# A mixture-of-experts block on one core: experts taken in an order computed on the chip

**Profiler page.** How to read it: one execution, slowest core, us unless ns; L and a number is a source line. 1 busy time by engine, 2 the same in 40 slices (tenths; PEclk the granted TensorE clock), 3 DMA queues, 4 the chain that set the end, 5 groups by cost and what they waited for, 6 DMA issues and landing times.

```text
span 1248.2 us, 28051 instructions
## 1 busy us (share of the span) xinstructions
PE 1055.7 (85%) x11069; PEld 524.6 (42%) x11070; DVE 309.1 (25%) x862; ACT 185.3 (15%) x403; POOL 109.3 (9%) x217
## 2 busy tenths in 40 slices
PE   3999999999996666668999999976669699969996
PEld 1777876645442222223444444432224244424443
DVE  0266445445221111111222222211112122212223
ACT  2331124424110000001111111100001011101112
POOL 7020002030100000000000000000000001000000
PEclk9899999998997887887999999997789799989998
DMA  9942136898999999999999969999999999999665
GB/s 367 408 166 90 68 137 226 335 387 297 428 426 427 426 427 429 425 427 429 428 427 428 426 276 427 423 427 428 428 427 425 428 428 429 425 428 428 258 272 216
DMA packets 49521, 455.85 MB, mean 365 GB/s; under 512 B 4790, under 2 KB 5916, under 8 KB 17104
## 3 DMA queue, kind: packets, MB, share of 16 engines
q1 hardware_dynamic: 43152, 417.91, 80.6%
q10 hardware_dynamic: 4960, 33.09, 6.4%
q0 software_dynamic: 1376, 4.38, 1.1%
HBM read 454.29 MB, written 1.07 MB: 365 GB/s over the span
## 4 chain that ended last, share of the span: by engine, by line
PE 54%; DMA 17%; SPq 15%; DVE 8%; issue 2%; another core or an unknown queue 1%; ACT 1%; ACTq 0%; DVEq 0%
PE bank L2017 21%; DMA raw<-in_w_gate_up 11%; PE bank L2031 10%; SPq L409 8%; PE bank L1582 7%; SPq L421 4%; DMA dn<-in_w_down 4%; PE bank L1989 3%; SPq L425 3%; PE bank L1908 2%; PE bank L2040 2%; DVE aT L1478 1%; DMA raw<-in_w_in 1%; DVE gated L1463 1%
## 5 line engine op out<-in xcount | busy, mean ns | idle before, releaser
L2017 PE MATMUL bank<-raw,xT 128*32 128x512 f32 x1600 | 214.6, 683 | 89.8 <-DMA raw<-in_w_gate_up 82.4
L2017 PE MATMUL bank<-odd,xT 128*32 128x512 f32 x1664 | 206.1, 644 | 48.0 <-DMA odd<-in_w_gate_up 48.0
L1463 DVE TENSOR_TENSOR gated<-bank,bias_i 128x256 f32<-128x256 f32 x51 | 21.6, 424 | 612.9 <-PE bank L2040 612.9
L2017 PEld LDWEIGHTS bank<-raw,xT 128*32 128x32 f32 x1600 | 55.6, 119 | 232.3 <-issue 132.0
L938 ACT ACTIVATE evg<-bank 128x512 f32<-128x512 f32 x51 | 30.5, 597 | 708.8 <-PE bank L2017 708.8
L2017 PEld LDWEIGHTS bank<-odd,xT 128*32 128x32 f32 x1664 | 57.9, 115 | 180.3 <-issue 117.2
L661 POOL TENSOR_TENSOR gatehot<-onehot,gates 128x128 f32<-128x128 f32 x102 | 54.9, 557 | 896.8 <-PE bank L2005 859.8
L2031 PE MATMUL bank<-raw,aT 128*32 128x256 f32 x2016 | 118.7, 380 | 7.7 <-DVE aT L1478 7.5
L1582 PE MATMUL bank<-hT,raw 128*128 128x256 f32 (+1 forms) x496 | 113.8, 388 | 2.2 <-DMA raw<-in_w_in 2.2
L1582 PEld LDWEIGHTS bank<-hT,raw 128*128 128x128 f32 (+1 forms) x496 | 93.2, 190 | 19.8 <-issue 3.0
L2031 PEld LDWEIGHTS bank<-raw,aT 128*32 128x32 f32 x2016 | 64.4, 110 | 55.2 <-issue 17.1
(11 more groups left out here) (411 smaller groups left out, 834.7 us busy)
## 6 DMA issues: line engine op xcount, KB each, us to landing
raw<-in_w_gate_up SPq DMA_DIRECT2D x64, 2048.0 KB, 33.8
odd<-in_w_gate_up SPq DMA_DIRECT2D x61, 2048.0 KB, 44.3
dn<-in_w_down SPq DMA_DIRECT2D x16, 2048.0 KB, 42.8
raw<-in_w_down ACTq DMA_DIRECT2D x31, 1024.0 KB, 11.4
raw<-in_w_down SPq DMA_DIRECT2D x15, 2048.0 KB, 39.4
raw<-in_w_down SPq DMA_DIRECT2D x19, 1024.0 KB, 39.1
dn<-in_w_down SPq DMA_DIRECT2D x16, 1024.0 KB, 42.1
raw<-in_w_in SPq DMA_DIRECT2D x7, 2048.0 KB, 17.0
```

What stands on the lines that cost most here:

```text
L1463: body.step("gate", tt(gated[:, :, :, :], turned[:, :, 0:2, :], bias_i[:, :, 0:2].unsqueeze(3).to_broadcast([P, 4, 2, CAP]), ALU.add))
L2017: g = mm(bank[5][j * CAP:(j + 1) * CAP, :], xT[:, u % 2, u // 2, :], gu_slab(u, p)[:, j * NC:(j + 1) * NC], start=u == 0, stop=u == KT - 1)
```

**Old kernel.**

| what | value |
|---|---|
| time, median of 3 runs (lowest, highest) | 1252.61 us (1247.39, 1253.58) |
| profiled execution, its own time | 1249.92 us |
| span of that execution | 1248.2 us |
| TensorE matmul busy | 1055.7 us, 85% |
| VectorE busy | 309.1 us, 25% |
| HBM traffic in steady stretches of the expert stage | 425 to 429 GB/s |
| HBM traffic, mean from 290 us to the end | 403 GB/s |
| items (gate/up and down passes) | 51 |
| gate/up of one item to that of the next, no wait for weights | 14.2 us (1179.49 to 1193.69) |
| chain that ended last: PE, DMA, SyncE's queue, VectorE | 54%, 17%, 15%, 8% |

**Reference program.**

```python
logits = (ht @ w_router).astype(jnp.float32) + b_router.astype(jnp.float32)
top_val, top_idx = lax.top_k(logits, TOP_K)
gates = jax.nn.softmax(top_val, axis=-1)
...
def expert_block(args):
    xblk, e = args
    gu = xblk @ w_gate_up[e] + b_gate_up[e]
    gate = jnp.minimum(gu[:, :D_EXPERT], SWIGLU_LIMIT)
    up = jnp.clip(gu[:, D_EXPERT:], -SWIGLU_LIMIT, SWIGLU_LIMIT)
    act = gate * jax.nn.sigmoid(SWIGLU_ALPHA * gate) * (up + 1)
    return act @ w_down[e] + b_down[e]
...
y = yb.reshape(cap, D) * buf_gate[:, None].astype(yb.dtype)
out = jax.ops.segment_sum(y, buf_tok, num_segments=T + 1)[:T]
```

**Patch.** VectorE computes an order of the experts from their block counts (`nblk`). Experts 0, 1 and 2 keep the first three places. The other 29 are ranked by block count by comparing all pairs of keys (`versus`, 32 x 32), and are given seats: the upper 14 take every second place, the lower 15 the places around them, so the order begins 0, 1, 2, rank 14, rank 0, rank 15, rank 1, and ends with rank 13 and rank 28. A second pairwise comparison, weighted by the block counts, gives the first item of each expert; the expert of each item (`items`) and the expert of each place (`order`) are found by comparisons, a reduction and a transpose on VectorE, where before a small matmul on TensorE was used. SyncE and ScalarE read `order` for the address of a transfer. The first and last items of the first three places are written early; the other tables are complete when `items_ready` reaches 7, for which VectorE, GpSimd and ScalarE wait before their first item, TensorE before the third place, and SyncE before the down weights of the third.

```diff
-            sp.wait_ge(S("items_ready"), 3)
+            sp.wait_ge(S("items_ready"), 2)
...
+            def expert_at(n):
+                return sp.value_load(order[0:1, n], min_val=0, max_val=NE - 1)
...
-            next_gu(1, before, 0)
+            next_gu(2, before, 0)
+            sp.wait_ge(S("items_ready"), TABLES)
             with sp.Fori(1, NE // 2 - 1) as q:
                 for p in range(2):
...
+                    next_dn(expert_at(bass.ds(n, 1)), before, p)
...
+                    next_gu(expert_at(bass.ds(n + 1, 1)), before, 1 - p)
...
-            pool.wait_ge(S("items_ready"), 4)
+            pool.wait_ge(S("items_ready"), TABLES)
...
+                act_e.wait_ge(S("items_ready"), TABLES)
+                following = act_e.value_load(order[0:1, e], min_val=0, max_val=NE - 1)
                 act_e.wait_ge(S("dn_mm"), 4 * after)
-                load_dn(act_e, e + 1, 3, 0)
+                load_dn(act_e, following, 3, 0)
...
+            step(stt(key[:, :], nblk[:, :], float(NE), slots[:, :], ALU.mult, ALU.add))
+            step(ts(key[:, 0:3], slots[:, 0:3], -1.0, -float(NE * NE), ALU.mult, ALU.add))
...
             take_xT(0)
...
+            step(tt(versus[:, :, :], key[:, :].unsqueeze(1).to_broadcast([P, NE, NE]),
+                    key[:, :].unsqueeze(2).to_broadcast([P, NE, NE]), ALU.is_gt))
+            step(v.tensor_reduce(rank[:, :], versus[:, :, :], AX.X, ALU.add))
+            step(ts(seat[:, :], rank[:, :], 13.5, -29.0, ALU.is_ge, ALU.mult))
+            step(stt(seat[:, :], rank[:, :], 2.0, seat[:, :], ALU.mult, ALU.add))
+            step(ts(seat[:, 0:3], slots[:, 0:3], -5.0, None, ALU.add))
+            step(tt(versus[:, :, :], seat[:, :].unsqueeze(1).to_broadcast([P, NE, NE]),
+                    seat[:, :].unsqueeze(2).to_broadcast([P, NE, NE]), ALU.is_lt))
+            step(tt(versus[:, :, :], versus[:, :, :], nblk[:, :].unsqueeze(1).to_broadcast([P, NE, NE]), ALU.mult))
+            step(v.tensor_reduce(rank[:, :], versus[:, :, :], AX.X, ALU.add))
...
-            dve.wait_ge(S("items_ready"), 4)
+            dve.wait_ge(S("items_ready"), TABLES)
...
-            pe.wait_ge(S("sel_ready"), 3)
-            mm(bank[2][0:1, 3 * P:4 * P], isum[:, 0:1], ident[:, :], start=True, stop=True).then_inc(S("rank_mm"), 1)
...
+            pe.wait_ge(S("items_ready"), TABLES)
             with pe.Fori(1, NE // 2) as q:
```

More of the change, by code:

```diff
@@ L45 @@
 MAXB = T // CAP
+TABLES = 7
 KSTEPS = 4
@@ L140, in build @@
         gate2q = moe("gate2q", [P, NQ])
+        sort = Region(base + 18 * SLOT + 2048)
+        key = sort("key", [P, NE])
+        rank = sort("rank", [P, NE])
+        seat = sort("seat", [P, NE])
+        spans = sort("spans", [P, 2, NE])
+        hits = sort("hits", [P, 3, NE])
+        sort = Region(base + 17 * SLOT)
+        versus = place("versus", [P, NE, NE], BF16, sort.at)[0]
+        until = sort("until", [P, 3, NE])
+        column = sort("column", [P, 3, NE])
+        row = sort("row", [P, 3, NE])
         assert moe.at <= base + 19 * SLOT
@@ L149, in build @@
         ones = moe("ones", [P, P])
+        order = place("order", [1, NE], I32, moe.at)[0]
         hsum = moe("hsum", [P, CAP])
@@ L278, in build @@
         stri = rt("stri", [P, P])
-        iota_p = rt("iota_p", [P, 1])
-        icmp = rt("icmp", [P, NE])
+        item_of = rt("item_of", [P, 3])
+        seat_of = rt("seat_of", [P, 1])
+        found = rt("found", [P, 5])
         biasT = at_slot(16, "biasT", [P, NE, 4, 4])
         xtmp = at_slot(15, "xtmp", [P, NC])
-        isum = rt("isum", [P, 1])
         ss2 = rt("ss2", [P, 4])
@@ L511, in next_gu @@
                     sp.wait_ge(*gu_done(before, 2 * v + 1))
-                    load_gu(sp, e + 1, v, p)
+                    load_gu(sp, e, v, p)
+            def expert_at(n):
+                return sp.value_load(order[0:1, n], min_val=0, max_val=NE - 1)
             def next_dn(e, before, p):
@@ L521, in _ @@
             before = sp.value_load(last_item[0:1, 0:1], min_val=0, max_val=NI)
-            next_gu(1, before, 0)
+            next_gu(2, before, 0)
+            sp.wait_ge(S("items_ready"), TABLES)
             with sp.Fori(1, NE // 2 - 1) as q:
                 for p in range(2):
[L525 to L529, removed]
+                    n = 2 * q + p
+                    before = sp.value_load(last_item[0:1, bass.ds(n - 2, 1)], min_val=0, max_val=NI)
+                    next_dn(expert_at(bass.ds(n, 1)), before, p)
+                    before = sp.value_load(last_item[0:1, bass.ds(n - 1, 1)], min_val=0, max_val=NI)
+                    next_gu(expert_at(bass.ds(n + 1, 1)), before, 1 - p)
             before = sp.value_load(last_item[0:1, NE - 4:NE - 3], min_val=0, max_val=NI)
-            next_dn(NE - 2, before, 0)
+            next_dn(expert_at(slice(NE - 2, NE - 1)), before, 0)
             before = sp.value_load(last_item[0:1, NE - 3:NE - 2], min_val=0, max_val=NI)
-            next_gu(NE - 2, before, 1)
-            next_dn(NE - 1, before, 1)
+            e = expert_at(slice(NE - 1, NE))
+            next_gu(e, before, 1)
+            next_dn(e, before, 1)
             before = sp.value_load(last_item[0:1, NE - 2:NE - 1], min_val=0, max_val=NI)
@@ L650, in _ @@
             keep(stri[:, :], [[1, P]], -1, -1)
-            g.iota(iota_p[:, :], pattern=[[0, 1]], base=-1, channel_multiplier=1,
-                   allow_small_or_imprecise_dtypes=True).then_inc(S("consts"), 1)
+            for q in range(CT):
+                rows = slice(q * CAP, (q + 1) * CAP)
+                step(g.iota(item_of[rows, :], pattern=[[CAP, 3]], base=-1, channel_multiplier=1,
+                            allow_small_or_imprecise_dtypes=True))
+                step(g.iota(seat_of[rows, :], pattern=[[0, 1]], base=-4, channel_multiplier=1,
+                            allow_small_or_imprecise_dtypes=True))
+            g.memset(found[:, :], 0.0).then_inc(S("consts"), 1)
             def weigh(i):
@@ L977, in _ @@
             act_e.wait_ge(S("init_mm"), 1)
-            act_e.wait_ge(S("items_ready"), 4)
+            act_e.wait_ge(S("items_ready"), 1)
+            act_e.wait_ge(S("items_ready"), TABLES)
             a.activation(sig[:, 0, 0, 0:1], ident[:, 0:1], ACT.Silu)
@@ L986, in _ @@
                         item(i)
-                    last_slab(e, after)
+                    last_slab(bass.ds(e + 1, 1), after)
             after = act_e.value_load(first_item[0:1, NE - 2:NE - 1], min_val=1, max_val=NI)
@@ L994, in _ @@
                 if p == 0:
-                    last_slab(NE - 2, after)
+                    last_slab(slice(NE - 1, NE), after)
             a.activation(spare[:, :], ident[:, 0:1], ACT.Sqrt)
@@ L1392, in _ @@
             step(ts(nblk[:, :], nblk[:, :], -ROUND, None, ALU.add))
[L1393 to L1396, removed]
+            step(v.tensor_tensor_scan(ends[:, 1:4], ones[:, 0:3], nblk[:, 0:3], 0.0, ALU.mult, ALU.add))
+            v.tensor_copy(first_item[:, 0:4], ends[0:1, 0:4]).then_inc(S("items_ready"), 1)
+            ts(last_item[:, 0:3], ends[0:1, 1:4], -1.0, None, ALU.add).then_inc(S("items_ready"), 1)
+            v.tensor_copy(spans[:, 0, :], slots[:, :])
+            step(stt(key[:, :], nblk[:, :], float(NE), slots[:, :], ALU.mult, ALU.add))
+            step(ts(key[:, 0:3], slots[:, 0:3], -1.0, -float(NE * NE), ALU.mult, ALU.add))
             def take_xT(i):
@@ L1406, in _ @@
             take_xT(0)
[L1407 to L1410, removed]
-            step(stt(pos[:, :, :], pos[:, :, :], 1.0, sel[:, :, :], ALU.add, ALU.mult))
@@ L1412, in _ @@
-            dve.wait_ge(S("rank_mm"), 3)
-            v.tensor_copy(items[:, :], bank[2][0:1, 3 * P:3 * P + NI + 3]).then_inc(S("items_ready"), 1)
+            step(tt(versus[:, :, :], key[:, :].unsqueeze(1).to_broadcast([P, NE, NE]),
[3 more added lines that the diff above has]
+            step(stt(seat[:, :], rank[:, :], 2.0, seat[:, :], ALU.mult, ALU.add))
@@ new lines, in _ @@
+            step(ts(seat[:, 0:3], slots[:, 0:3], -5.0, None, ALU.add))
[3 more added lines that the diff above has]
+            step(v.tensor_reduce(rank[:, :], versus[:, :, :], AX.X, ALU.add))
+            tt(spans[:, 1, :], rank[:, :], nblk[:, :], ALU.add)
@@ new lines, in _ @@
+            step(stt(pos[:, :, :], rank[:, :].unsqueeze(1).to_broadcast([P, TT, NE]), float(CAP), ranks, ALU.mult, ALU.add))
+            tt(hits[:, :, :], item_of[:, :].unsqueeze(2).to_broadcast([P, 3, NE]),
+               rank[:, :].unsqueeze(1).to_broadcast([P, 3, NE]), ALU.is_ge)
+            step(tt(until[:, :, :], item_of[:, :].unsqueeze(2).to_broadcast([P, 3, NE]),
+                    spans[:, 1:2, :].to_broadcast([P, 3, NE]), ALU.is_lt))
+            step(tt(hits[:, :, :], hits[:, :, :], until[:, :, :], ALU.mult))
@@ new lines, in _ @@
+            tt(until[:, :, :], hits[:, :, :], slots[:, :].unsqueeze(1).to_broadcast([P, 3, NE]), ALU.mult)
+            step(stt(pos[:, :, :], pos[:, :, :], 1.0, sel[:, :, :], ALU.add, ALU.mult))
```

(14 more changed lines are left out.)

**Forecast.** The prediction took the weight stream to bound the kernel from 305 us on. It summed 10 us (first stop) + 8 (end) - 5 (table) to 13 us gained, giving 1240 us, range 1226 to 1256 us.

**Outcome.** The kernel now needs 0.61% less time.

The changed kernel takes 1242.71 us (median of 8 runs, 1239.35 to 1244.21) against 1249.83 us before (8 runs): a ratio of 0.9939, 95% interval 0.992 to 0.9958, a gain of 7.1 us. The profiled execution has a span of 1237.4 us; it is the shortest of its 8 runs, 3.4 us under their median.

A forecast was written before the change was run, and what follows sets the result against it.

The forecast's parts named there:

- three terms (10 + 8 - 5) and one zero: Stop near 725 us gone, 10 us gained; end 8 us shorter; table at the start costs 5 us; 22 us stop unchanged.
- bound by the weight stream: From 305 us on, one expert's 12.58 MB take 29.4 us at 428 GB/s, while a block costs TensorE 14.2 us.
- The first stop: Near 725 us, after a run of two- and three-block experts; with a small one between large ones it goes, 10 us gained.
- The five-block expert's stop: From about 1173.5 to 1195.5 us before; the expert moves to fifth place and the 22 us stay, only earlier.
- The table costs 5 us: At the start, table ready near 313 instead of 303.37 us; first block waits some 7 us, about 2 hidden, 5 lost.
- The end gains 8 us: After the last weights land, with one small expert last, the tail shrinks from 23 to about 15 us.
- The way to end slower: Start costs the full 10 us, further four-block experts stop the stream about 8 us each, end wins nothing: 1262 us; slower 0.11.

**Why the prediction was right in direction and high in gain.**

The main cause of the measured gain: alternating large and small experts removes the stop of the weight stream near 725 us, worth 11.2 us of lost stream time, because a one-block expert gives TensorE the time to catch up that a three-block one took: a pair of the two took TensorE 58.6 us, and the stream needs 58.8 us for its weights. The number that shows it: with the experts in their old order and only the five-block expert moved forward, the kernel took 1250.22 us and kept a stop of 7.4 us; with alternation it took 1242.71 us and had no such stop. So at least 7.4 of the 11.2 us are alternation's own. The other effects nearly cancel: the shorter end, which moving the five-block expert alone gives as well, is worth 5.0 us, the table takes 6.4 us, and the five-block expert's stop grew by 1.4 us. With the table and the old order the kernel took 1256.78 us, 7.4 us more than before the change.

The forecast was 1240 us, a gain of 13 us, from three terms (10 + 8 - 5) and one zero. The 1242.71 us are inside the range given, 1226 to 1256 us; the gain by the medians is 7.1 us, just over half of the one forecast. That the time came within 3 us of the 1240 us is partly luck: the 13 us were taken off the median of three runs before, 1252.61 us, where eight runs gave 1249.83 us, so the base was 2.8 us too high while the gain was 5.9 us too large. Step by step:

- That the kernel is bound by the weight stream, and that a microsecond in which the stream stops is a microsecond of the end: held. The lost stream time and the end, summed over the four places, give 8.4 us; the two spans from the first gate/up pass on differ by 8.5 us.
- The first stop goes, 10 us: it went, 11.2 us.
- The five-block expert's stop stays, 22 us, only earlier: it stayed, 25.1 us after and 23.7 us before, measured the same way. With two sets of buffers the stream went on for 24 to 26 us behind the start of this expert's first down pass, less than the 29 us of one further expert, while the last of the five blocks started about 45 us behind it (44.5 us before, 46.5 us after). Those are about three blocks of 14.2 us and not the four that the forecast named, but its 22 us did not come from that count. In every order that was run this expert stopped the stream, for 23.7 to 27.5 us.
- The table costs 5 us: right in mechanism, a little small. The stop measured 6.4 us. The table came 9.5 us later in relation to the first gate/up pass, about the ten that the forecast had, though its working was loose: 0.69 us for 512 elements make 6.9 us for five passes over 1024, not 6, and they took 1.22 us each, 6.1 us. The first block was late by 8.6 us and not by 7: TensorE waited 6.65 us, and its matmuls behind the wait ran slower. Of that the stream did not feel 2.2 us, as forecast. That the table's length makes it was shown by lengthening it: with 6.1 us more work on VectorE the stop was 6.1 us longer and the kernel took 1250.06 us.
- The end gains 8 us: this is the term that was mis-sized most; it gained 5.0 us. The forecast let the last weights of before land by 1225 us, counting one expert's 12.58 MB from the issue at 1195.46 us. The DMA windows show the stream busy until about 1230.5 us: the last quarter of the down matrix has one buffer for all experts, so the one of expert 30 was issued only at 1208.09 us and that of expert 31 at 1223.50 us, after the down pass of the expert ahead of each, and the final gain was loaded as well. The end was thus 17.7 us and not 23. After the change it is 12.7 us, less than the 15 us forecast.
- The way to end slower, by four-block experts that stop the stream: these inputs have none. Besides the five-block expert there are three of three blocks; all others have one or two.

So of the 4.6 us between the forecast 13 and the 8.4 of the profiled pair, 3 come from the end, 1.4 from the start and 1.4 from the five-block expert's stop, against 1.2 gained on the first stop. The 7.1 us of the medians cannot be split in the same way: they hold the stretch before the experts too, and the start of the experts differs by up to 6.3 us between the profiled executions of kernels that are equal up to there.

That only the sum of the work matters is refuted by the run with the experts in falling order of size: the same 51 blocks, the same bytes and the same table took 1291.17 us, because after the five-block expert each three-block expert adds 14 us of stop while TensorE is late, and one-block experts at the end cannot give back what the stream has lost.

**What to carry to other kernels.**

Where a stream of equal loads feeds work of unequal length through two buffer sets, lay out for each piece when its buffer is released against when the stream has run out of buffers; only runs in which the work falls behind by more than the slack cost time, and interleaving long and short pieces removes those, but not the stop of a single piece that is longer than the slack. Put the computation of such an order where nothing waits for it: here the table is on the path and gives back 6.4 us of what the order earns. Let each engine wait only for the entries that it needs: here 3.3 us of the delay are work that starts only behind the whole table. What splitting that wait would save was not tried. To size an end, list every transfer that is still to come, also the late ones with a buffer of their own.

**What the runs showed of the hardware.**

Waiting for the table cost TensorE more than the wait: the first block came 8.6 us later, the wait itself was 6.65 us. Windows of after around it:

```profile
308.00:314.00 6.00, 0.00 (x0) 0.00 (x0) 2.98 (x16) 2.08 (x3) 0.76 (x2) 0.85 1.00 429
314.00:320.00 6.00, 5.46 (x40) 2.81 (x40) 2.82 (x10) 0.80 (x2) 0.51 (x2) 0.58 1.01 434
```

Nothing ran on TensorE from 308 to 314 us, and in the next 6 us the mean granted clock was 0.58, most of it at the lower of the two levels (1.2 and 2.4 GHz). The gather right behind the wait took 1.93 us (314.54 us in the timeline of after); the same 16 matmuls before the change, in the timeline of before, took 1.05 us, right behind the first gate/up pass and with no idle stretch ahead:

```profile
309.97 1.05 PE L1989 MATMUL bank<-h,onehot 128*32 128x256 f32 x16
```

The Trainium skill, "TensorE: Matmul & The Clock Gate", What's actually happening, says that the throttled state is the default and that activity releases it; the trace agrees, with the fall after the idle stretch and a granted clock of 1.00 again from 320 us on. At the end of the kernel, where TensorE follows the stream, the same fall did not move the time: from 1205 to 1215 us it was busy for 6.00 of 10 us at a granted clock of 0.50, while the stream ran at 433 GB/s. Of the gate/up pass there three quarters took 3.64 us each, against 1.92 us for the last one, which came behind them, and behind each of the three TensorE still waited 1.3 to 3.2 us for the next weights.
